# Neighbourhood attention in an encoder block: tiles of 8 rows by 16 columns, key blocks of 32 columns, both heads in one step

### What does this kernel compute?

```python
row_start = jnp.clip(r_idx - kh // 2, 0, rows - kh)                      # kh = 8
col_idx = jnp.clip(c_idx - NA_KW // 2, 0, GRID_W - NA_KW)[:, None] + jnp.arange(NA_KW)   # NA_KW = 16
...
    bias = rpb[:, row_off[:, None, None], col_off[None]]
    s_loc = jnp.einsum('bqhd,bkqjhd->bhqkj', qr, kr).reshape(B, H, GRID_W, kh * NA_KW)
    s_loc = s_loc.astype(jnp.float32) * scale + bias[None]
    s_met = jnp.einsum('bqhd,bmhd->bhqm', qr, km).astype(jnp.float32) * scale + mb[None, :, None, :]
    p = jax.nn.softmax(jnp.concatenate([s_loc, s_met], axis=-1), axis=-1).astype(v.dtype)
    return (jnp.einsum('bhqkj,bkqjhd->bqhd', p_loc, vr) + jnp.einsum('bhqm,bmhd->bqhd', p_met, vm))
```

### What does the change do?

A step now takes a tile of 8 rows by 16 columns of queries for both heads of the unit, so a unit has 12 such steps and one for the meta queries. Its keys are a window of 32 columns by 12 rows (8 for the sample): 384 or 256 columns for each head, read with a stride from the keys. The queries are put in tile order when they leave PSUM, and V is copied by DMA from SBUF to SBUF into the order of the key blocks. The bias in DRAM is rebuilt with 32 columns, filled by 78 small copies instead of 16, and brought in by 34 DMAs for each of 12 slots (two buffers) instead of 6 for each head and unit. The meta keys of both heads share one transpose and one weighted matmul. Scores, exponentials and transposed blocks now have one buffer each; the projection has two banks instead of one, and a step holds a whole chunk of it. V is projected first, and its transposition moves from the start of a unit into the steps of the unit before, in the differential attention too. The rotary tables are shortened, and the buffer for swapped halves is single.

```diff
+WIN, QW, QR = 32, 16, 8
+WSTART = (0, 8, 24, 32)
+KROWS = (12, 12, 8)
+KCOLS = tuple(n * WIN for n in KROWS)
+SLOT = sum(KCOLS) + 3 * N_META
+BOFF = (0, KCOLS[0] + N_META, KCOLS[0] + KCOLS[1] + 2 * N_META)
+TROWS = 32
+VCH = 24
+SLOT_DMAS = 31 + 3
...
-    for a in range(2):
-        for t in range(FULL):
-            first, tiles = (0, PT) if t < PT else (PT, FULL - PT)
-            i = t - first
-            k0 = min(max(i - 2, 0), tiles - 4)
-            ninth = first + k0 + 4 if 2 <= i <= tiles - 3 else None
-            out.append((a, t, P, first + k0, ninth, 2 * k0 - 2 * i + KH - 1))
-        out.append((a, FULL, TAIL, None, None, 0))
-    return out
+    for ct, blocks in enumerate(((0,), (1, 2), (3,))):
+        for block in blocks:
+            for kind in range(3):
+                out.append((ct, kind, block))
...
+        def window(tile, f, kind, block):
+
+            base = (0, 4 * GRID_W, N_PROMPT)[kind]
+            rows = tile[f, base:base + KROWS[kind] * GRID_W].rearrange("p (r k) -> p r k", k=GRID_W)
+            return rows[:, :, WSTART[block]:WSTART[block] + WIN]
+
+        def queries(tile, f, kind, block):
+            base = kind * QR * GRID_W + block * P
+            return tile[f, base:base + P]
...
+        def key_chunks(kind, block):
+
+            first = (0, 1, 4)[kind]
+            return [4 * (first + j) + block for j in range(KCOLS[kind] // P)]
...
+            runs = [(0, c, 1, 0, KW - 1 - c) for c in range(half)] + [(0, half, QW - half, 0, half - 1)]
+            runs += [(1, 0, QW, 0, half - 1)]
+            runs += [(2, 0, half + 1, half, half - 1)] + [(2, c, 1, KW, KW - 1 - c) for c in range(half + 1, QW)]
+            for ct, c, n, k0, off in runs:
+                for row0, nrow, roff in ((0, ROFF, 0), (ROFF + 1 + 3, KH, 3)):
+                    dst0 = (ct * QW + c) * CS + row0 * WIN + k0
+                    for h in range(NA_HEADS) if n > 1 else (None,):
+                        if h is None:
+                            src = bass.AP(tensor=rpb.tensor, offset=roff * COFF + off, ap=[[ROFF * COFF, NA_HEADS], [COFF, nrow], [1, KW]])
+                            dst = bass.AP(tensor=bias_h, offset=dst0, ap=[[HS_, NA_HEADS], [WIN, nrow], [1, KW]])
+                        else:
+                            src = bass.AP(tensor=rpb.tensor, offset=(h * ROFF + roff) * COFF + off, ap=[[0, n], [COFF, nrow], [1, KW]])
+                            dst = bass.AP(tensor=bias_h, offset=h * HS_ + dst0, ap=[[CS + 1, n], [WIN, nrow], [1, KW]])
...
+            def load_bias(i):
+
+                u, ct, b = i // 3, i % 3, i % 2
+
+                def piece(r, at_col, row0, nrow):
+                    src = bias_d[2 * u:2 * u + 2, ct, :, row0 * WIN:(row0 + nrow) * WIN]
+                    dst = bass.AP(tensor=bias, offset=(QW * r * 2 + b) * 2 * SLOT + at_col,
+                                  ap=[[4 * SLOT, QW], [SLOT + N_META, 2], [1, nrow * WIN]])
+                    sp.dma_start(dst, src.rearrange("h c n -> c h n")).then_inc(bias_in[b], 16)
+
+                M0 = ROFF + 1
+                for r in range(QR):
+                    if r < 4:
+                        piece(r, BOFF[0], KH - 1 - r, KH)
+                        piece(r, BOFF[0] + KH * WIN, M0 + 11, 4)
+                    else:
+                        piece(r, BOFF[0], M0 + KH - 1 - r, 12)
+                    if r < 5:
+                        piece(r, BOFF[1], M0 + 3 - r, 12)
+                    else:
+                        piece(r, BOFF[1], M0 + 11, 4)
+                        piece(r, BOFF[1] + 4 * WIN, KH - 1 - r, KH)
+                    piece(r, BOFF[2], KH - 1 - r, KH)
+                for kind in range(3):
+                    w = KCOLS[kind]
+                    dst = bass.AP(tensor=bias, offset=b * 2 * SLOT + BOFF[kind] + w,
+                                  ap=[[4 * SLOT, P], [SLOT - w, 2], [1, N_META]])
+                    sp.dma_start(dst, meta_bias[2 * u:2 * u + 2, :].partition_broadcast(P)).then_inc(bias_in[b], 16)
...
+            def load_windows(u, block):
+
+                sp.wait_ge(v_evac, 4 * (u + 1) + CREDIT)
+                if u > 0:
+                    sp.wait_ge(na_o, NS * (u - 1) + max(s for s, x in enumerate(NA) if x[2] == block) + 1)
+                for r in range(4):
+                    p0 = (r % 2) * GRID_W + WSTART[block]
+                    sp.dma_start(v_na[WIN * r:WIN * r + WIN, block::4, :],
...
+                    if u < UNITS - 1:
+                        for block in {7: (0, 1), 10: (2,), 13: (3,)}.get(s, ()):
+                            load_windows(u + 1, block)
+                    for ct in range(3):
+                        if s == first_of[ct + 1] and 3 * u + ct + 2 < 3 * UNITS:
+                            sp.wait_ge(na_sb, 2 * (NS * u + s) + CREDIT)
+                            load_bias(3 * u + ct + 2)
...
+                            w = KCOLS[kind]
+                            copy(et_na[:, 0, 0:w], ps[:, 4 * BANK:4 * BANK + w]).then_inc(na_et_a, 1)
...
+                        for a in range(2):
+                            act.wait_ge(na_sb, 2 * (u * NS + s) + a + 1 + CREDIT)
+                            if s >= 4:
+                                act.wait_ge(na_mix, u * NS + s - 3 + CREDIT)
+                            act.activation(e_na[0:rows, exps(a, w)], e_na[0:rows, exps(a, w)], ACT.Exp,
+                                           bias=nmax[0:rows, a, 0:1], scale=-1.0,
+                                           accum_out=ssum[0:rows, s % 4, a:a + 1]).then_inc(na_e, 1)
...
+                            w = KCOLS[kind]
+                            dve.tensor_copy(et_na[:, 1, 0:w], ps[:, 5 * BANK:5 * BANK + w])
+                        dve.tensor_copy(et_meta[:, 0:rows], ps[0:2 * N_META, 3 * BANK:3 * BANK + rows]).then_inc(na_et_d, 1)
...
+                        for a in range(2):
+                            c0 = a * SLOT + BOFF[k] + (KCOLS[0] if kind is None and a == 0 else 0)
+                            dve.tensor_tensor_reduce(
+                                out=e_na[0:rows, exps(a, w)], in0=ps[0:rows, a * BANK:a * BANK + w + N_META],
+                                in1=bias[0:rows, i % 2, c0:c0 + w + N_META],
+                                scale=-1.0, scalar=3e38, op0=ALU.add, op1=ALU.min,
+                                accum_out=nmax[0:rows, a, 0:1]).then_inc(na_sb, 1)
...
+                    pe.wait_ge(na_sb, 2 * (u * NS + s) + CREDIT)
...
+                    w = KCOLS[kind]
+                    for a in range(2):
+                        f = slice(a * DH, a * DH + DH)
+                        o = a * BANK + main_at(a)
+                        pe.matmul(ps[:, o:o + w], queries(qT, f, kind, block), window(kT, f, kind, block), start=True, stop=True)
+                    for a in range(2):
+                        f = slice(a * DH, a * DH + DH)
+                        o = a * BANK + meta_at(a, w)
+                        ins = pe.matmul(ps[:, o:o + N_META], queries(qT, f, kind, block), kT[f, N_REAL:N_REAL + N_META],
                                         start=True, stop=True)
...
+                def transposed(n):
+                    ct, kind, block = NA[n]
+                    pe.wait_ge(na_e, 2 * (u * NS + n) + 2)
...
+                    w = KCOLS[kind]
+                    for a in range(2):
+                        first = (mid - N_META - w, mid + N_META)[a]
+                        for j in range(w // P):
+                            off = (4 + a) * BANK + j * P
+                            pe.transpose(ps[:, off:off + P], e_na[:, first + j * P:first + (j + 1) * P], ident[:, :])
+                    pe.transpose(ps[0:2 * N_META, 3 * BANK:3 * BANK + P], e_na[:, both], ident[:, :]).then_inc(na_t, 1)
...
+                def weighted(n):
+                    ct, kind, block = NA[n]
+                    if kind is not None:
+                        pe.wait_ge(vw_in[block], 64 * (u + 1))
+                    pe.wait_ge(vm_ready, u + 1)
+                    pe.wait_ge(na_et_a, u * per_a + ets[n])
+                    pe.wait_ge(na_et_d, u * NS + n + 1)
...
+                    ins = pe.matmul(ps[0:rows, 2 * BANK:2 * BANK + P], et_meta[:, 0:rows], v_meta[:, :], start=True,
+                                    stop=kind is None)
+                    if kind is not None:
+                        chunks = key_chunks(kind, block)
+                        for a in range(2):
+                            f = slice(a * DH, a * DH + DH)
+                            for j, vc in enumerate(chunks):
+                                ins = pe.matmul(ps[:, 2 * BANK + a * DH:2 * BANK + a * DH + DH], et_na[:, a, j * P:(j + 1) * P],
+                                                v_na[:, vc, f], start=False, stop=(a == 1 and j == len(chunks) - 1))
+                    ins.then_inc(na_o, 1)
+
+                pe.wait_ge(pj_evac, NCH * u + NCH)
+                scores(0)
+                for half in range(2):
+                    project(u + 1, 0, half, 6, 2)
```

(166 more changed lines are left out.)

290 lines of the change are left out of this document (132 added, 158 removed).

### What did one profiled run look like?

The page is one execution under the profiler, slowest core; times in us unless marked ns, Lnnn a source line. Parts: engine busy times, 40 slices in busy tenths (PEclk is TensorE's granted clock), DMA queues, the critical chain, the costliest instruction groups (busy, mean ns, idle before and its releaser), DMA issues.

```text
span 3460.8 us, 52068 instructions
## 1 busy us (share of the span) xinstructions
PE 3177.5 (92%) x20241; PEld 2925.0 (85%) x20241; DVE 1948.2 (56%) x3242; ACT 1525.7 (44%) x2458; POOL 176.0 (5%) x177
## 2 busy tenths in 40 slices
PE   3999999999999879809999999999999999999993
PEld 3988888887877567609999999999999999999993
DVE  5122323455755822386667666766676667666763
ACT  3232222333333512215555555555555556555652
POOL 1000000000000010000100110001100100100001
PEclk7999999988989979859999999999999999999996
DMA  4111111110100133226777777777777777777774
GB/s 140 40 29 33 27 27 27 31 33 23 39 21 17 59 104 121 73 84 214 238 234 235 224 239 233 236 223 239 233 237 222 239 233 238 222 239 232 238 213 179
DMA packets 618388, 516.49 MB, mean 149 GB/s; under 512 B 37400, under 2 KB 597528, under 8 KB 618168
## 3 DMA queue, kind: packets, MB, share of 16 engines
q1 hardware_dynamic: 609976, 487.72, 45.4%
q0 software_dynamic: 8192, 25.70, 3.7%
HBM read 466.56 MB, written 40.86 MB: 147 GB/s over the span
## 4 chain that ended last, share of the span: by engine, by line
PE 58%; issue 34%; DVE 3%; DMA 2%; POOL 1%; ACT 1%; SPq 0%; ACTq 0%; POOLq 0%; DVEq 0%
PE ps L1580 36%; PE ps L1581 16%; PE ps L1507 5%; DMA xt<-x_all_dram 1%; PE ps L1625 1%; DVE top_i L1157 1%; DVE top_v L1155 1%; DVE aff L1158 1%; PE ps L1574 1%; DMA raw<-w_up_dram 0%; PE ps L1525 0%; POOL rstd L1638 0%; DMA y_dram<-yo 0%; POOL rstd_d L1638 0%; DVE x L1097 0%
## 5 line engine op out<-in xcount | busy, mean ns | idle before, releaser
L1580 PE MATMUL ps<-xe,w_hi 128*128 128x392 f32 x4096 | 1195.0, 364 | 8.0 <-DVE xe L1200 8.0
L1581 PE MATMUL ps<-xe,w_lo 128*128 128x196 f32 x4096 | 1034.0, 252 | 0.0
L1187 DVE TENSOR_TENSOR w_lo<-raw,w_hi 128x2048 fp32r<-128x2048 f32 x384 | 875.8, 2284 | 11.9 <-ACT w_hi L564 11.9
L1581 PEld LDWEIGHTS ps<-xe,w_lo 128*128 128x128 f32 x4096 | 783.8, 191 | 0.0
L1580 PEld LDWEIGHTS ps<-xe,w_hi 128*128 128x128 f32 x4096 | 769.8, 188 | 8.3 <-DVE xe L1200 8.3
L564 ACT ACTIVATE w_hi<-raw 128x2048 fp32r<-128x2048 f32 x384 | 732.0, 1910 | 95.6 <-DMA raw<-w_gate_dram 75.3
L1580 PE MATMUL ps<-hid,w_hi 128*128 128x392 f32 x2048 | 609.4, 366 | 0.0
L1581 PE MATMUL ps<-hid,w_lo 128*128 128x196 f32 x2048 | 516.8, 252 | 0.0
L1581 PEld LDWEIGHTS ps<-hid,w_lo 128*128 128x128 f32 x2048 | 391.4, 191 | 0.0
L1580 PEld LDWEIGHTS ps<-hid,w_hi 128*128 128x128 f32 x2048 | 384.5, 188 | 0.0
L1220 DVE TENSOR_TENSOR gusum<-ps,part 128x392 f32<-128x392 f32 x256 | 145.1, 567 | 394.8 <-ACT part L564 394.8
(11 more groups left out here) (166 smaller groups left out, 3714.1 us busy)
## 6 DMA issues: line engine op xcount, KB each, us to landing
raw<-w_gate_dram SPq DMA_DIRECT2D x128, 1024.0 KB, 5.2
raw<-w_up_dram SPq DMA_DIRECT2D x128, 1024.0 KB, 5.2
raw<-w_down_dram SPq DMA_DIRECT2D x128, 1024.0 KB, 5.3
wqkv<-w_in_dram SPq DMA_DIRECT2D x24, 512.0 KB, 3.7
xt<-x_all_dram SPq DMA_DIRECT2D x12, 512.0 KB, 4.2
mixs<-mixed_heads SPq DMA_DIRECT2D x12, 512.0 KB, 4.7
xr<-x_all_dram SPq DMA_DIRECT2D x12, 512.0 KB, 4.2
residual_rows<-x SPq DMA_DIRECT2D x12, 512.0 KB, 4.8
```

The source lines that it names most:

```text
L1187: dve.tensor_tensor(w_lo[:, n % NW, :], raw[:, n % NRAW, :], w_hi[:, n % NW, :].bitcast(f32), ALU.subtract).then_inc(lo_done, 1)
L1580: pe.matmul(out, w_hi[:, slot, cols], x.rearrange("p h n -> p (h n)"), start=first, stop=False)
L1581: return pe.matmul(out[:, 0:SLOTS], w_lo[:, slot, cols], x[:, 0, :], start=False, stop=last)
```

### How fast was the old version?

| | |
|---|---|
| median of 3 runs | 3468.6 us (3458.52 to 3468.64) |
| profiled execution: time, span | 3463.17 us, 3460.8 us |
| busy over the span | PE 92%, PEld 85%, DVE 56%, ACT 44%, POOL 5% |
| mean granted TensorE clock | 0.943 |
| chain that ended last | PE 58%, issue 34%, DVE 3%, DMA 2% |

### What was expected?

The prediction took TensorE's work to bound the neighbourhood stage. From 3468.6 us it took 146 us for four units and added 24 us for bare unit ends, giving about 3345 us, between 3295 and 3390 us.

### What happened to the run time?

Change in run time: -3.2%.

The changed kernel takes 3356.75 us (median of 4 runs, 3354.27 to 3361.42) against 3468.62 us: ratio 0.968, 95% interval 0.966 to 0.971, 112 us less. Its profiled execution has a span of 3354.4 us.

| us | before | after |
|---|---|---|
| neighbourhood stage, first score | 129.5 | 141.7 |
| its length, to the last weighted matmul | 577.5 | 456.8 |
| differential stage | 511.1 | 513.7 |
| the rest, to the end | 2242.7 | 2242.2 |

What follows compares the result with a forecast made beforehand.

Steps and rivals of the forecast that it cites:

- bare ends of units: Last two steps of a neighbourhood unit, without projection to fill TensorE under single buffers: 6 us a unit, 24 us added.
- TensorE's work sets the stage: Neighbourhood stage: TensorE is busy 98 to 100 us of every 100, so the stage is as long as its work.
- The price of the dropped instructions: Neighbourhood unit, by weight loads: 106 x 206 ns is 22 us, 53 x 143 ns 8 us, narrow scores 3 us.
- The scores: Neighbourhood unit: 48 wide scores shrink from 512 to 341 columns on average, a third of 48 x 655 ns, 10 us.
- The discount of 0.85: Neighbourhood unit: instruction durations overlap, so 0.85 of the 43 us saving is taken: 36 us, or 146 us for four units.
- The DMA queue: Neighbourhood stage: 34 bias DMAs per slot issued on one queue; at 2 us each, a slot takes 68 us against 30 to 50.
- the way to a slower end: Neighbourhood stage follows the bias DMA queue at 12 x 68 us, kernel near 3700 us; chance of slower 0.05.
- The differential stage: Differential attention stage: gains a few us at its unit starts, left out of the sum.

### Why the prediction came close, and where its terms were off

The kernel became 112 us faster, from 3468.6 to 3356.75 us, because TensorE, which is busy 98 to 100 us of every 100 in the neighbourhood stage before and 98.5 in the middle units after, has less to do there: a steady unit of two heads went from 145.4 to 100.7 us. With all of that work put back as idle repeats a unit took 139.4 us again, and the kernel 3502.6. The forecast was 3345 us, in a range of 3295 to 3390. Its mechanism was right; that its sum came within 12 us is partly luck. It took off 146 us for four units, where four steady units would have given 4 x 44.7 = 179, and added 24 us for bare ends of units, which cost nothing new, where some 70 us were lost to a queue of DMAs at the start and in the last unit, which it left out.

- **"TensorE's work sets the stage."** Right. 38.7 of the 44.7 us that a unit lost came back with the work. Of the other 6.0 us, 4 to 5 are the clock, by an estimate from the granted clock of the units (0.95 before, 0.98 with the work put back): at the end of a unit it falls to 1.2 GHz, for 13.7 to 17.1 us before and for 6.8 with the work put back. The forecast has no term for this. Some 1.5 us are left for the new order of the steps.
- **The price of the dropped instructions**, 33 us a unit for 106 weighted matmul instructions, 53 transposes and 16 narrow scores, by the durations of their weight loads (206, 143 and some 200 ns). Too dear by nearly two: put back alone, they cost 16.8 us a unit, 96 ns each (106 at full clock, by the same estimate), and 62 us in the kernel. Weight loads lie beside other work, so the duration of one is not what it adds: in a unit of 116.6 us with these instructions matmuls are busy for 115.2 us and weight loads for 108.9.
- **The scores.** The forecast counted narrower windows, 10 us a unit, and saw no more in "both heads in one step". The columns are worth some 6 to 9 us (from the groups and by difference; not run alone). But the two heads' score matmuls, which read the lower and the upper 64 partitions, now follow each other directly and run at the same time: 0.97 us for both heads, 0.97 us for one alone. With half a projection chunk put between them the kernel took 3402.3 us: 45.5 us of the gain, 12.7 us a unit, are this. The Trainium skill, TensorEngine Tiling (Array Packing), section Tiling Modes, counts two halves of 64 rows as two tiles and says that different tiles can execute weight loads and matmuls in parallel; by that rule the gain was to be had, and the trace agrees.
- **The discount of 0.85** to 36 us a unit, for overlap, was laid on a sum that was too high in one term and lacked two. The undiscounted 43 us came near the 44.7 measured, but by errors that cancel: 16 us too much for the instructions, 13 missing for the heads and 6 for the clock and the order.
- **The bare ends of units, 24 us.** Measured: 1.4 to 1.5 us of waits at the end of each of the first three units, 2.8 at the last, some 7 us in all, and before the change a unit had 2.1 us of them too. So the change added none. Single buffers cost next to nothing: VectorE's sum over 400 columns takes 557 ns and the exponential 621, and TensorE has other work meanwhile.
- **The DMA queue.** It stood in the forecast only as the way to a slower end, at 2 us an issue throughout the stage. It takes 0.5 us for a piece of a bias slot, 16 to 17 us for a slot, and in the middle units TensorE never waits for it. What was left out of the sum is the beginning: 78 small copies at 0.70 us, V's windows and two slots stand in a row on one queue ahead of the first step, with the next weights behind them. TensorE waits 35.5 us for VectorE's first bias sum and 8.8 us ahead of it, then runs 6.7 us at a granted clock of 0.53. In the last unit rotary swaps (copies that the rotary embedding needs) stand behind a slot, another 12.0 us. Moving one weight load ahead gave back 20 us, spreading that slot 13 more (3323.5 us), with nothing left out; leaving out the copies gave 22 us. By the profiles the stage starts 12.2 us later, the first unit, from the first score on, became only 2.6 us shorter (137.6 to 135.0) and the last one 25.8 (145.4 to 119.6), where a steady one became 44.7 shorter: that is where the 70 us are.
- **The differential stage**, left out as a gain of a few us, is 2.6 us longer in the one profile. No run shows why.

What stays open: what the columns are worth with the heads side by side, why the clock falls for a shorter time at the ends of the new units, and the 16.1 us that TensorE still waits for the first sum in the fastest of these kernels, behind V's windows and its bias.

### What carries over to other kernels?

Price removed matmuls by what they add to a group, the start of the next group less the start of this one in the timeline, and not by the duration of a matmul or a weight load: 12 weighted matmul instructions of the changed kernel hold TensorE for 1.39 us (300.93 to 302.32), 116 ns each, with weight loads of 195 ns. Where two matmuls of 64 partitions work on opposite halves, put them next to each other (here they write different PSUM banks; one bank for both was not tried) and read in the timeline whether the pair takes as long as one. When a change turns few DMAs into many, count the issues ahead of the first step that needs them, times the time of one issue, and look at what unrelated load stands behind them in the queue.

### What did the runs show of the hardware?

- Two f32 score matmuls on opposite halves of the partitions run fully at the same time: 0.97 us for two heads with 384 columns and the meta keys, and for one.
- One issue of a small DMA of three dimensions holds the queue for 0.5 to 0.7 us: 78 of them took 54.75 us, while the 16 DMA engines were busy for 13% of that time. The Trainium skill, DMA: Bandwidth & Descriptors, section Issuing engines are not separate DMA queues, calls the time to initiate a DMA usually small relative to the DMA itself; here the issues of a chain were what the kernel waited for (with 77 of the copies left out it took 22 us less).
- In 41 us with 5.5 us of work TensorE had a mean granted clock of 0.62, then 0.53 over the next 6.7 us, and 1.00 in the 88 us behind them. At the end of a unit with 2.1 us of waits it had 0.50 over 13.7 us in the kernel before.
